# The joint of two transformer blocks: the order in which eight tiles are normed, turned and multiplied

## The chip, the cores and the metric

The kernel runs on one core of a Trainium2 chip. The metric is the device time of one execution in microseconds, the median of several executions.

## The reference, cut to what matters

Two blocks with different weights follow one another; x has 1024 rows of 1024 features. Only the joint is needed here: the end of the first block, and of the second block the norm and the columns of its input product that are called z, and b and a.

```python
def rmsnorm(x, w):
    xf = x.astype(jnp.float32)
    y = xf * lax.rsqrt(jnp.mean(xf * xf, axis=-1, keepdims=True) + EPS)
    return (y * w.astype(jnp.float32)).astype(x.dtype)

# end of first_block
    x = x + g_f * ec_moe(h2, w_router, w_gate, w_up, w_down)
    return rmsnorm(x, norm_final)

# start of second_block (rmsnorm_2 is the same norm)
    h = rmsnorm_2(x, norm_mix_w)
    proj = h @ w_in
    qa, ka, va, za, ba, aa, qb, kb, vb, ga, gb = jnp.split(proj, IN_SPLITS, axis=-1)
    ...
    oa = (rmsnorm_2(oa, gdn_norm_w) * jax.nn.silu(za)) ...
```

## The kernel before, in words

The joint is `join_blocks`, one program block for each engine, between `experts` (the first block's experts) and the features of the second block. The 1024 rows are eight tiles of 128 rows, and each step is done tile by tile.

For tile t the steps are these. SyncE loads its rows from the experts' sums in HBM (L1398 for tile 0 within `experts`, L1543 for the others). VectorE weighs them with the first norm's weights (`first`, L1615). ScalarE squares the rows and sums the squares (L1589), takes the root (`roots`, L1571), and squares and sums the weighed rows (L1594). VectorE inverts the root (L1619), scales the weighed rows, which gives x (L1622), and makes from both sums the mean square of x (L1624); these three are `second`. ScalarE takes its root (`roots2`, L1575). VectorE inverts it and norms x (`third`, L1629 and L1632). TensorE turns the normed tile in eight pieces by products with an identity (`turn`, L1678) into two banks of PSUM, those of even tiles apart from those of odd ones. ScalarE moves pieces 0 to 3 out (L1580) and VectorE pieces 4 to 7 (L1639), each times its columns of `norm_mix`, the weights of the second norm; both functions are called `turned_out`. TensorE then multiplies the turned tile with `w_z` (`gate`, L1689): eight products in the program, 16 records in the trace, with a result in bank t modulo 4. ScalarE applies silu to it (L1603), VectorE weighs it (L1668), and SyncE stores it.

The order on each engine is written out by hand, as a loop over t in which the steps of different tiles stand behind one another; each engine works its list from the top. Before, the loops of ScalarE and VectorE run over t = 0 to 10: the squares and `first` of tile t, the roots and `second` of tile t - 1, `third` of tile t - 2, `turned_out` of tile t - 3. ScalarE's silus stand behind the whole loop. TensorE turns tiles 0 and 1, and then multiplies tile 0, turns 2 and 3, multiplies 1, turns 4 and 5, multiplies 2, turns 6 and 7, multiplies 3 and all others. Behind product 5 stand the products for b and a with `w_ba` (L1706), and behind product 6 those that pick their rows (L1712).

Three waits bind this order on TensorE. A turning of tile t from tile 2 on waits until tile t - 2 has been moved out. A product waits for both copies of its own tile. A product from tile 4 on also waits until silu has read the bank that it writes:

```python
if t >= 4:
    pe.wait_ge(copied, t - 3)
```

SyncE's list in the joint is: seven tile loads, `norm_mix` (L1544), fourteen small constants, `w_ba`, two pieces of feature weights, the stores of x as tiles are scaled, `w_v` once all tiles are turned, and the stores of z.

Of the kernel before, what the change touches and what calls it, by code (L numbers as in the profile page):

```python
# [8 lines left out]
ALU = mybir.AluOpType  # L9
ACT = mybir.ActivationFunctionType  # L10
# [4 lines left out]
D = 1024  # L15
KD = D // P
# [26 lines left out]
NF2 = FF2 // P  # L43

# [1325 lines left out]
def experts(c, k, d):  # L1370
# [9 lines left out]
    with nc.Block(no_gpsimd_drain=True) as block:  # L1380
        @block.sync
        def _(sp):
# [13 lines left out]
            sp.dma_start(k.w_z[:, :, :], d["w_z"]).then_inc(k.w_z_in, 16)  # L1396
            sp.wait_ge(s["y_added"], 16 * NE)
# [128 lines left out]
def join_blocks(c, k, d, loads, x, xw, junk, stat, hT, w_z, w_ba, ring, ring_in, ba_rows, z, w_v, T, T3):  # L1526
# [7 lines left out]
    x_out, mix_in = [c.sem(f"x2_out{i}") for i in range(NT)], c.sem("norm_mix_in")  # L1534
# [4 lines left out]
    with nc.Block(no_gpsimd_drain=True) as block:  # L1539
        @block.sync  # L1540
        def _(sp):
            for t in range(1, NT):
                sp.dma_start(x[:, t, :], k.y_dram[P * t:P * t + P, :]).then_inc(k.tile_in[t], 16)  # L1543
            sp.dma_start(k.norm_mix[:, :], d["norm_mix"]).then_inc(mix_in, 16)  # L1544
# [21 lines left out]
        def _(act):  # L1566
# [17 lines left out]
            for t in range(NT + 3):  # L1584
                if t < NT:
                    act.wait_ge(k.tile_in[t], 16 * 3)
                    if t:
                        act.wait_ge(squared, t)
                    nc.scalar.activation(junk[:, 0, :], x[:, t, :], ACT.Square, scale=D ** -0.5, accum_out=stat[:, 0, t:t + 1]).then_inc(squared, 1)  # L1589
                    roots(t)  # L1590
                    act.wait_ge(weighed, t + 1)
                    if t:
                        act.wait_ge(weighed_sq, t)
                    nc.scalar.activation(junk[:, 1, :], xw[:, t, :], ACT.Square, scale=D ** -0.5, accum_out=stat[:, 3, t:t + 1]).then_inc(weighed_sq, 1)  # L1594
                if 1 <= t < NT + 1:
                    roots2(t - 1)
                if t >= 3:
                    if t == 3:
                        act.wait_ge(mix_in, 16)
                    turned_out(t - 3)  # L1600
# [11 lines left out]
        def _(dve):  # L1612
# [4 lines left out]
            def second(t):  # L1617
                dve.wait_ge(rooted, t + 1)
                nc.vector.reciprocal(stat[:, 2, t:t + 1], stat[:, 1, t:t + 1]).then_inc(inverted, 1)  # L1619
                dve.wait_ge(inverted, t + 1)  # L1620
                dve.wait_ge(weighed, t + 1)
                nc.vector.tensor_scalar(x[:, t, :], xw[:, t, :], stat[:, 2, t:t + 1], None, ALU.mult).then_inc(scaled, 1)  # L1622
                dve.wait_ge(weighed_sq, t + 1)
                nc.vector.scalar_tensor_tensor(stat[:, 4, t:t + 1], stat[:, 3, t:t + 1], stat[:, 2, t:t + 1], stat[:, 2, t:t + 1],  # L1624
                                               ALU.mult, ALU.mult).then_inc(passed, 1)

# [7 lines left out]
            def turned_out(t):  # L1634
                dve.wait_ge(turned, t + 1)
                if t == 0:
                    dve.wait_ge(mix_in, 16)
                for q in range(4, KD):
                    last = nc.vector.tensor_scalar(hT[:, q, P * t:P * t + P], turned_at(t, q), k.norm_mix[:, q:q + 1], None, ALU.mult)  # L1639
                last.then_inc(by_dve, 1)  # L1640
# [4 lines left out]
            for t in range(NT + 3):  # L1645
                if t < NT:
                    first(t)
                if 1 <= t < NT + 1:
                    second(t - 1)
                if 2 <= t < NT + 2:  # L1650
                    third(t - 2)
                if t >= 3:
                    turned_out(t - 3)
# [17 lines left out]
        def _(pe):  # L1671
# [21 lines left out]
            turn(1)  # L1693
            for t in range(NT):
                gate(t)
                if t < 3:
                    turn(2 * t + 2)
                    turn(2 * t + 3)
# [18 lines left out]
def first_experts(c, k, d):  # L1717
# [32 lines left out]
    k.w_z, k.w_z_in = c.area("w_z", F + 5680, KD, 512), c.kept_sem("w_z_in")  # L1750
    experts(c, k, d)
# [1713 lines left out]
def second_block(c, k, d, out):  # L3465
# [21 lines left out]
    k.norm_mix = put("norm_mix", KD)  # L3487
# [326 lines left out]
```

## Time and profile before

| | |
|---|---|
| median of 3 executions | 3216.71 us (3215.26 to 3219.42) |
| the profiled execution | 3216.84 us, span 3215.1 us |
| TensorE busy | 3044.6 us, 95% of the span |
| VectorE busy | 1534.7 us, 48% |
| ScalarE busy | 816.0 us, 25% |
| GpSimd busy | 832.8 us, 26% |

A row of the timeline begins with its start and its length in us from the span's start, then the engine (PE is TensorE's products, DVE VectorE, ACT ScalarE, POOL GpSimd, PEld TensorE's loads of weights), the line, the operation, what it writes and reads, and how many such follow (x16). In brackets stands how long the engine was idle before it, and what ended that. A table by stretch gives for each engine the busy time, and the clock that TensorE was granted: 1.00 is 2.4 GHz and 0.50 is 1.2 GHz.

### The profile page before, as it was taken

Reading aid. Unit: us, or ns where it says so; the run is one execution under the profiler, and the core shown is the slowest. Engines: PE = TensorE matmul, PEld = TensorE weight load, DVE = VectorE, ACT = ScalarE, POOL = GpSimd, SP = SyncE. Lnnn points to the kernel's source line nnn. Section 1 sums busy time; section 2 is a strip of 40 time slices with the busy share of each in tenths; the row PEclk is TensorE's granted clock in tenths of the full one; section 3 lists DMA queues with packets and bytes.
Section 4 is the critical chain, followed back from the end, with each engine's and each line's share of the span. In section 5 each row is a group of like instructions: output and inputs, shape, how many; then the busy total and the mean of one; then the engine's idle time right before and its main releaser. Section 6 shows DMA issues by size and latency. Waiting matters only on the chain. (4 is left out here: it accounts for less than half of the span.)

```text
span 3215.1 us, 36998 instructions
## 1 busy us (share of the span) xinstructions
PE 3044.6 (95%) x14522; PEld 1731.2 (54%) x14522; DVE 1534.7 (48%) x2532; ACT 816.0 (25%) x1658; POOL 832.8 (26%) x660
## 2 busy tenths in 40 slices
PE   7999999999949999799999998999998999999999
PEld 4457656665424444344456656444445666665444
DVE  2346537676451111524322465313768777775234
ACT  3226524543211111412212126211011222221001
POOL 0005401012100100023022215412616655561323
PEclk9999999999979999899999999999999999999999
DMA  7210000001287886501000130012211112117543
GB/s 296 79 53 29 1 27 1 26 2 55 79 345 304 333 337 242 189 32 39 30 24 28 53 138 2 33 40 79 88 69 42 77 79 79 66 53 276 172 128 137
DMA packets 72316, 334.57 MB, mean 104 GB/s; under 512 B 10960, under 2 KB 12496, under 8 KB 58320
## 3 DMA queue, kind: packets, MB, share of 16 engines
q1 hardware_dynamic: 67536, 315.42, 25.8%
q0 software_dynamic: 4608, 16.78, 2.1%
q8 instruction: 117, 1.92, 0.2%
q14 instruction: 55, 0.45, 0.0%
HBM read 283.92 MB, written 48.23 MB: 103 GB/s over the span
## 5 line engine op out<-in xcount | busy, mean ns | idle before, releaser
L3369 PE MATMUL banks<-down_ring,down_sums 128*128 128x512 f32 x440 | 191.1, 597 | 3.4 <-DVE down_ring L3396 3.4
L837 PE MATMUL banks<-kT_b,qT_b_and_w_out 96*128 96x512 f32 (+1 forms) x384 | 158.8, 523 | 3.7 <-ACT prob_b L899 2.4
L3071 PE MATMUL banks<-hT,ffn_raw 128*128 128x512 f32 x352 | 156.5, 598 | 2.4 <-PEq L2557 1.3
L329 PE MATMUL banks<-w_in,hT 128*128 128x512 f32 (+1 forms) x384 | 157.1, 567 | 1.2 <-PEq L157 1.2
L3187 DVE SCALAR_TENSOR_TENSOR ffn_acc<-ffn_u,s_ffn_taps,ffn_acc 128x1023 f32<-128x1023 f32 x88 | 131.6, 1505 | 30.4 <-ACT ffn_acc L3124 28.8
L730 POOL TENSOR_TENSOR prob<-prob,softmax_columns 128x640 f32<-128x640 f32 (+1 forms) x64 | 75.4, 1199 | 262.6 <-DVE softmax_columns L688 262.6
L3369 PEld LDWEIGHTS banks<-down_ring,down_sums 128*128 128x128 f32 x440 | 84.1, 191 | 110.1 <-issue 103.9
L1792 PE MATMUL banks<-hT,side_ring 128*128 128x512 f32 x256 | 126.6, 614 | 1.3 <-PEq L2344 1.3
L1439 PE MATMUL banks<-expert_wg,expert_xT 128*128 128x512 f32 x256 | 114.7, 602 | 2.3 <-ACT expert_xT L1476 1.7
L1518 DVE TENSOR_TENSOR expert_h<-banks,expert_silu 128x512 f32<-128x512 f32 x16 | 11.1, 691 | 219.2 <-ACT expert_silu L1485 219.2
L329 PEld LDWEIGHTS banks<-w_in,hT 128*128 128x128 f32 x384 | 71.9, 190 | 77.9 <-issue 77.9
L1455 PE MATMUL banks<-expert_wd,expert_hT 128*128 128x512 f32 x256 | 112.6, 592 | 1.2 <-DVE expert_y L1510 1.2
L1439 PE MATMUL banks<-expert_wu,expert_xT 128*128 128x512 f32 x256 | 112.5, 592 | 0.0
L874 DVE TENSOR_REDUCE softmax_columns_b<-banks 128x1 f32<-128x1280 f32 x64 | 95.4, 1490 | 33.2 <-PE banks L837 33.2
L3071 PEld LDWEIGHTS banks<-hT,ffn_raw 128*128 128x128 f32 x352 | 67.4, 192 | 79.3 <-issue 76.3
L899 ACT ACTIVATE prob_b<-banks,softmax_columns_b 128x1280 f32<-128x1280 f32 x64 | 84.9, 1327 | 96.5 <-DVE softmax_columns_b L874 96.5
L1416 POOL DMA_INDIRECT expert_sums<-expert_y,idxT x16 | 25.3, 1582 | 319.4 <-DVE expert_y L1510 319.4
L815 PE MATMUL banks<-ident,prob_b 128*128 128x128 f32 x640 | 104.7, 278 | 0.9 <-ACT probT_b L903 0.4
L815 PEld LDWEIGHTS banks<-ident,prob_b 128*128 128x128 f32 x640 | 76.5, 140 | 52.0 <-issue 44.7
L3089 PE MATMUL banks<-ffn_split_rows,ffn_split_sums 128*128 128x256 f32 x352 | 84.4, 383 | 3.6 <-ACT ffn_chain L3114 3.6
L2667 PE MATMUL banks<-hT,gate_ring 128*128 128x512 f32 x192 | 85.1, 592 | 0.7 <-PEq L609 0.7
L730 POOL TENSOR_TENSOR band_prob<-band_prob,band_cols 128x640 f32<-128x640 f32 (+4 forms) x64 | 61.7, 986 | 92.4 <-DVE band_cols L688 92.4
(625 smaller groups left out, 6118.6 us busy)
## 6 DMA issues: line engine op xcount, KB each, us to landing
down_ring<-in_w_down SPq DMA_DIRECT2D x132, 256.0 KB, 2.9
expert_wg<-in_w_gate SPq DMA_DIRECT2D x16, 2048.0 KB, 15.3
expert_wu<-in_w_up SPq DMA_DIRECT2D x16, 2048.0 KB, 20.7
expert_wd<-in_w_down SPq DMA_DIRECT2D x16, 2048.0 KB, 8.6
ffn_raw<-in_w_ffn SPq DMA_DIRECT2D x22, 1024.0 KB, 6.1
wmod_slab<-in_w_mod SPq DMA_DIRECT2D x6, 2048.0 KB, 8.0
act_rows<-ffn_acc SPq DMA_DIRECT2D x22, 512.0 KB, 2.6
act_rows<-act_rows SPq DMA_DIRECT2D x22, 512.0 KB, 8.2
```

The source lines that it names most:

```text
L329: last = nc.tensor.matmul(c.ps[:, base + a:base + b], h[:, q, :], k.w_in[i][:, q, 0:b - a], start=q == 0, stop=q == KD - 1)
L730: nc.gpsimd.tensor_tensor(prob[:, s % 3, e, 0:m], prob[:, s % 3, e, 0:m], col[:, s % 4, 0, e:e + 1].to_broadcast([P, m]), ALU.mult).then_i ...
L815: last = nc.tensor.transpose(turn_bank(u, i)[:, P * j:P * j + P], prob[:, u % 3, P * (a + j):P * (a + j) + P], k.ident[:, :])
L837: last = nc.tensor.matmul(scores(u)[:, a:b], heads[u // 2].q[u % 2], heads[u // 2].keys[u % 2][:, a:b], start=True, stop=True, skip_group_ ...
L874: nc.vector.reduce_max(st[:, 0, u % 2:u % 2 + 1], scores(u), AX.X, negate=True).then_inc(negmax, 1)
L1439: last = nc.tensor.matmul(c.bank(b), xT[:, e % 2, q, :], w[e % 3][:, q, :], start=q == 0, stop=q == KD - 1)
L1455: last = nc.tensor.matmul(c.bank(5 + half), hT[:, f, :], wd[e % 3][:, f, BANK * half:BANK * half + BANK], start=f == 0, stop=f == KF - 1)
L1792: last = nc.tensor.matmul(self.c.bank(6 + half), self.ring[:, f % 2, q, :], self.hT[:, q, BANK * half:BANK * half + BANK], start=q == 0, s ...
L2667: last = nc.tensor.matmul(product(g, m), wt[:, q, :], b[:, q, :], start=q == 0 and m != 2, stop=q == kt(g) - 1, skip_group_check=True)
L3071: last = nc.tensor.matmul(c.bank(fi), wt[:, q, :], x[:, q, :], start=q == 0 and m != 2, stop=q == 3, skip_group_check=True)
L3187: nc.vector.scalar_tensor_tensor(acc[:, fi, g, j:SEQ], u[:, g, fi, 0:SEQ - j], k.ffn_taps[:, (f * 2 + g) * 4 + 2 - j:(f * 2 + g) * 4 + 3 - j],
L3369: return nc.tensor.matmul(c.bank(4 * (p % 2) + t), stationary_of(s)[:, P * t:P * t + P], w[s % RING][:, 0, :], start=j == 0, stop=j == N - 1)
```

## The change

The change orders the joint anew; what is computed stays the same.

- Tile 0 goes through `first`, `second`, `third` (and its squares and `roots2` on ScalarE) before the other tiles begin. From then on each step of the loops takes `first` and the squares of tile t, `second`, `third` and `roots2` of tile t - 1, and `turned_out` of tile t - 2.
- In `second` the mean square of x is made before x is scaled.
- `norm_mix` is loaded in `experts`, behind `w_z`, under a semaphore of its own; its place in SBUF stays, and is now fixed by the constant `NORM_MIX`.
- TensorE turns tile 0 alone before the first product, tiles 1 and 2 behind product 0, 3 and 4 behind product 1, 5 and 6 behind product 2, and 7 behind product 3.

```diff
@@ experts, SyncE
             sp.dma_start(k.w_z[:, :, :], d["w_z"]).then_inc(k.w_z_in, 16)
+            sp.dma_start(k.norm_mix[:, :], d["norm_mix"]).then_inc(k.norm_mix_in, 16)
             sp.wait_ge(s["y_added"], 16 * NE)
@@ join_blocks, SyncE
                 sp.dma_start(x[:, t, :], k.y_dram[P * t:P * t + P, :]).then_inc(k.tile_in[t], 16)
-            sp.dma_start(k.norm_mix[:, :], d["norm_mix"]).then_inc(mix_in, 16)
             for dst, src in loads:
@@ join_blocks, ScalarE
-            for t in range(NT + 3):
...
+            squares(0)
+            roots2(0)
+            squares(1)
+            act.wait_ge(k.norm_mix_in, 16)
+            for t in range(2, NT + 2):
+                if t < NT + 1:
+                    roots2(t - 1)
                 if t < NT:
...
-                if 1 <= t < NT + 1:
-                    roots2(t - 1)
-                if t >= 3:
-                    if t == 3:
-                        act.wait_ge(mix_in, 16)
-                    turned_out(t - 3)
+                    squares(t)
+                turned_out(t - 2)
             for t in range(NT):
                 act.wait_ge(product, t + 1)
@@ join_blocks, VectorE
-            for t in range(NT + 3):
+            first(0)
+            second(0)
+            third(0)
+            first(1)
+            for t in range(2, NT + 2):
                 if t < NT:
                     first(t)
-                if 1 <= t < NT + 1:
+                if t < NT + 1:
                     second(t - 1)
-                if 2 <= t < NT + 2:
-                    third(t - 2)
-                if t >= 3:
-                    turned_out(t - 3)
+                    third(t - 1)
+                turned_out(t - 2)
@@ join_blocks, TensorE
             turn(0)
-            turn(1)
             for t in range(NT):
                 gate(t)
-                if t < 3:
-                    turn(2 * t + 2)
-                    turn(2 * t + 3)
+                for n in ((1, 2), (3, 4), (5, 6), (7,), (), (), (), ())[t]:
+                    turn(n)
                 if t == 5:
```

TensorE's list in the joint, before. A turning is x8 (`ident`, `x_weighed`), a product x8 (`w_z`); the first row is the turning of tiles 0 and 1.

```order
L1678 MATMUL banks<-ident,x_weighed 128x128 x16
L1689 MATMUL banks<-w_z,hT_9812 128x512 x8
L1678 MATMUL banks<-ident,x_weighed 128x128 x16
L1689 MATMUL banks<-w_z,hT_9812 128x512 x8
L1678 MATMUL banks<-ident,x_weighed 128x128 x16
L1689 MATMUL banks<-w_z,hT_9812 128x512 x8
L1678 MATMUL banks<-ident,x_weighed 128x128 x16
L1689 MATMUL banks<-w_z,hT_9812 128x512 x24
L1706 MATMUL banks<-hT_9812,w_ba 32x512 x16
```

The same list after the change, up to the same place.

```order
L1685 MATMUL banks<-ident,x_weighed 128x128 x8
L1696 MATMUL banks<-w_z,hT_9813 128x512 x8
L1685 MATMUL banks<-ident,x_weighed 128x128 x16
L1696 MATMUL banks<-w_z,hT_9813 128x512 x8
L1685 MATMUL banks<-ident,x_weighed 128x128 x16
L1696 MATMUL banks<-w_z,hT_9813 128x512 x8
L1685 MATMUL banks<-ident,x_weighed 128x128 x16
L1696 MATMUL banks<-w_z,hT_9813 128x512 x8
L1685 MATMUL banks<-ident,x_weighed 128x128 x8
L1696 MATMUL banks<-w_z,hT_9813 128x512 x16
L1711 MATMUL banks<-hT_9813,w_ba 32x512 x16
```

One turning has moved from ahead of product 0 to behind it, and the last turning from ahead of product 3 to between products 3 and 4.

ScalarE's list around the copy-out of tile 0, before: from `roots2` of tile 1 over the squares and root of tile 3 and `roots2` of tile 2 to the copy-out (`hT`).

```order
L1575 ACTIVATE join_stat<-join_stat,eps 128x1
L1589 ACTIVATE junk_9820,join_stat<-x_8446 128x1024
L1571 ACTIVATE join_stat<-join_stat,eps 128x1
L1594 ACTIVATE junk_9820,join_stat<-x_weighed 128x1024
L1575 ACTIVATE join_stat<-join_stat,eps 128x1
L1580 ACTIVATE hT_9812<-banks,s_norm_mix 128x128 x4
```

After, from `roots2` of tile 1 over the squares and root of tile 2 to the copy-out of tile 0.

```order
L1576 ACTIVATE join_stat<-join_stat,eps 128x1
L1589 ACTIVATE junk_9821,join_stat<-x_8446 128x1024
L1572 ACTIVATE join_stat<-join_stat,eps 128x1
L1594 ACTIVATE junk_9821,join_stat<-x_weighed 128x1024
L1581 ACTIVATE hT_9813<-banks,norm_mix 128x128 x4
```

The copy-out of tile 0 has moved up past the squares of one tile and one `roots2`; the squares of tiles 1 and 2 still stand ahead of it.

ScalarE's list at the end of the loop, before: the copy-outs of the last tiles, the table load and the silus (`z_rows`).

```order
L1575 ACTIVATE join_stat<-join_stat,eps 128x1
L1580 ACTIVATE hT_9812<-banks,s_norm_mix 128x128 x12
L1603 ACT_TABLE_LOAD
L1603 ACTIVATE z_rows<-banks 128x512 x6
L1606 ACTIVATE ba_rows<-banks 128x1024
```

The same place after.

```order
L1576 ACTIVATE join_stat<-join_stat,eps 128x1
L1581 ACTIVATE hT_9813<-banks,norm_mix 128x128 x8
L1608 ACT_TABLE_LOAD
L1608 ACTIVATE z_rows<-banks 128x512 x6
L1611 ACTIVATE ba_rows<-banks 128x1024
```

Two copy-outs instead of three stand behind the last root; the silu of product 0 still stands behind the copy-out of tile 7.

## Rows read from the trace of the kernel before

**Rows 1.** Busy time by stretch: length, PE, PEld, DVE, ACT, POOL, clock, DMA.

```profile
1319.80:1324.60 4.80, 3.74 (x16) 3.16 (x17) 4.16 (x11) 4.34 (x14) 0.00 (x0) 0.50 1.11 343
1324.60:1329.00 4.40, 4.40 (x6) 1.83 (x6) 4.33 (x11) 4.37 (x12) 0.00 (x0) 0.50 1.02 326
1333.70:1352.70 19.00, 19.00 (x81) 11.21 (x80) 13.41 (x38) 10.49 (x32) 0.00 (x0) 1.00 0.49 196
```

**Rows 2.** Timeline, the first tiles up to the turning of tile 0.

```profile
1313.93 1.04 ACT L1594 ACTIVATE junk<-x_weighed 128x1024 f32<-128x1024 f32 x1
...
1314.58 1.23 DVE L1615 TENSOR_TENSOR x_weighed<-x,tmp 128x1024 f32<-128x1024 f32 x1 [1.29 <-DMA x<-expert_sums]
1314.88 0.19 ACT L1594 ACTIVATION_READ_ACCUMULATOR junk<-x_weighed 128x1 f32 x1
1314.97 1.04 ACT L1589 ACTIVATE junk<-x 128x1024 f32<-128x1024 f32 x1
...
1315.92 0.75 DVE L1622 TENSOR_SCALAR x<-x_weighed,join_stat 128x1024 f32<-128x1024 f32 x1
...
1316.58 0.22 DVE L1624 SCALAR_TENSOR_TENSOR join_stat<-join_stat 128x1 f32<-128x1 f32 x1
...
1317.37 0.28 ACT L1575 ACTIVATE join_stat<-join_stat,eps 128x1 f32<-128x1 f32 x1
...
1319.03 0.76 DVE L1632 TENSOR_SCALAR x_weighed<-x,join_stat 128x1024 f32<-128x1024 f32 x1
...
1319.84 1.97 PE L1678 MATMUL banks<-ident,x_weighed 128*128 128x128 f32 x8 [18.73 <-DVE x_weighed L1632]
```

**Rows 3.** Timeline, the turning of tile 1 to the first product.

```profile
1322.83 1.97 PE L1678 MATMUL banks<-ident,x_weighed 128*128 128x128 f32 x8 [1.02 <-DVE x_weighed L1632]
...
1323.27 1.14 ACT L1580 ACTIVATE hT<-banks,s_norm_mix 128x128 f32<-128x128 f32 x4 [0.43 <-DMA s_norm_mix<-in_norm_mix]
...
1324.61 9.29 PE L1689 MATMUL banks<-w_z,hT 128*128 128x512 f32 x16
```

**Rows 4.** Timeline, turnings 2 and 3, copy-out of tile 2, product 1.

```profile
1333.74 1.91 PE L1678 MATMUL banks<-ident,x_weighed 128*128 128x128 f32 x16
...
1334.82 1.14 ACT L1580 ACTIVATE hT<-banks,s_norm_mix 128x128 f32<-128x128 f32 x4 [3.83 <-PE banks L1678]
...
1335.49 7.03 PE L1689 MATMUL banks<-w_z,hT 128*128 128x512 f32 x16
```

**Rows 5.** Timeline, copy-outs of tiles 6 and 7, products 3 to 5, silus.

```profile
1352.05 2.17 ACT L1580 ACTIVATE hT<-banks,s_norm_mix 128x128 f32<-128x128 f32 x8 [5.15 <-PE banks L1678]
...
1352.72 20.77 PE L1689 MATMUL banks<-w_z,hT 128*128 128x512 f32 x48
...
1354.24 1.28 ACT L1603 ACT_TABLE_LOAD   x1
...
1355.53 1.57 ACT L1603 ACTIVATE z_rows<-banks 128x512 f32<-128x512 f32 x3
```

**Rows 6.** Timeline of TensorE, starts behind idle times, and eight later products.

```profile
24.66 3.23 PE L144 MATMUL banks<-wmod_ring,silu_c 128*32 128x512 f32 x16 [2.99 <-DMA wmod_ring<-in_w_mod]
...
1396.72 5.37 PE L1922 MATMUL banks<-hT,feat_ring 128*128 128x512 f32 x8 [3.95 <-PEq L1539]
...
1401.93 3.60 PE L1922 MATMUL banks<-feat_rows,feat_w_sums 128*128 128x512 f32 x8
...
1627.58 0.67 PE L2227 MATMUL banks<-inv_gK,s_same 128*128 128x256 f32 x2 [3.23 <-PEq L2028]
...
2983.69 4.54 PE L3369 MATMUL banks<-down_ring,down_sums 128*128 128x512 f32 x6 [3.36 <-DVE down_ring L3396]
```

**Rows 7.** Busy time by stretch behind three of these starts, columns as before.

```profile
25.20:28.20 3.00, 3.00 (x18) 0.69 (x10) 0.26 (x1) 2.26 (x3) 0.00 (x0) 0.50 1.05 421
...
1627.60:1630.60 3.00, 3.00 (x28) 2.09 (x28) 0.07 (x1) 1.03 (x6) 0.00 (x0) 1.00 0.07 11
...
2984.50:2987.50 3.00, 3.00 (x5) 1.13 (x4) 2.25 (x4) 0.00 (x0) 0.00 (x0) 0.50 1.06 389
```

More of the change, by code:

```diff
@@ L43 @@
 NF2 = FF2 // P
+NORM_MIX = 2424
 class Chain:
@@ L1533, in join_blocks @@
     warmed = c.sem("join_warmed")
-    x_out, mix_in = [c.sem(f"x2_out{i}") for i in range(NT)], c.sem("norm_mix_in")
+    x_out = [c.sem(f"x2_out{i}") for i in range(NT)]
     rows_summed, ba_made, ba_out, ba_picked = c.sem("z_rows_summed"), c.sem("ba_made"), c.sem("ba_out"), c.sem("ba_picked")
@@ L1583, in _, with squares @@
             nc.scalar.activation(stat[:, 1, 0:1], k.eps[:, 0:1], ACT.Sqrt).then_inc(warmed, 1)
-            for t in range(NT + 3):
-                if t < NT:
[L1586 to L1594, printed above, removed]
-                if 1 <= t < NT + 1:
-                    roots2(t - 1)
-                if t >= 3:
-                    if t == 3:
-                        act.wait_ge(mix_in, 16)
-                    turned_out(t - 3)
+            def squares(t):
+                act.wait_ge(k.tile_in[t], 16 * 3)
+                if t:
+                    act.wait_ge(squared, t)
+                nc.scalar.activation(junk[:, 0, :], x[:, t, :], ACT.Square, scale=D ** -0.5, accum_out=stat[:, 0, t:t + 1]).then_inc(squared, 1)
+                roots(t)
+                act.wait_ge(weighed, t + 1)
+                if t:
+                    act.wait_ge(weighed_sq, t)
+                nc.scalar.activation(junk[:, 1, :], xw[:, t, :], ACT.Square, scale=D ** -0.5, accum_out=stat[:, 3, t:t + 1]).then_inc(weighed_sq, 1)
+            squares(0)
[5 more added lines that the diff above has]
+                    roots2(t - 1)
+                if t < NT:
+                    squares(t)
+                turned_out(t - 2)
             for t in range(NT):
@@ L1620, in second @@
                 dve.wait_ge(inverted, t + 1)
-                dve.wait_ge(weighed, t + 1)
-                nc.vector.tensor_scalar(x[:, t, :], xw[:, t, :], stat[:, 2, t:t + 1], None, ALU.mult).then_inc(scaled, 1)
                 dve.wait_ge(weighed_sq, t + 1)
@@ L1625, in second @@
                                                ALU.mult, ALU.mult).then_inc(passed, 1)
+                dve.wait_ge(weighed, t + 1)
+                nc.vector.tensor_scalar(x[:, t, :], xw[:, t, :], stat[:, 2, t:t + 1], None, ALU.mult).then_inc(scaled, 1)
             def third(t):
@@ L1636, in turned_out @@
                 if t == 0:
-                    dve.wait_ge(mix_in, 16)
+                    dve.wait_ge(k.norm_mix_in, 16)
                 for q in range(4, KD):
@@ L1750, in first_experts @@
     k.w_z, k.w_z_in = c.area("w_z", F + 5680, KD, 512), c.kept_sem("w_z_in")
+    k.norm_mix, k.norm_mix_in = c.area("norm_mix", NORM_MIX, KD), c.kept_sem("norm_mix_in")
     experts(c, k, d)
@@ L3486, in second_block @@
     k.pick4, k.pick8 = loaded("pick4", 4), loaded("pick8", 8)
-    k.norm_mix = put("norm_mix", KD)
+    assert at[0] == NORM_MIX
+    at[0] += KD
     k.conv_taps, k.ffn_taps = loaded("conv_taps", 12 * 4), loaded("ffn_taps", 2 * NF2 * 4)
```

## The prediction, made before the changed kernel ran

> **What bounds the kernel now.** I began with the busy shares of the page: TensorE is busy 95% of the span, so only its holes and its stretches at the lower clock can be won or lost. The join lies near 1311 to 1397 us, and the table by stretch shows where it is TensorE that is late. From 1319.8 to 1324.6 it works 3.74 of 4.80 us at the granted clock 0.50 (1.2 GHz). It then stays at 0.50 until 1329.0. From 1333.7 to 1352.7 it is busy 19.00 of 19.00 us at 1.00 (2.4 GHz) [rows 1]. So the hole lies ahead of the first product, and behind that the work is already dense.
>
> The timeline then says what the start waits for. VectorE starts the second tile's weighting at 1314.58, after 1.29 us of waiting for the load, and so leaves the first tile's scaling lying till 1315.92. ScalarE squares tile 1 (1314.97) before the second root of tile 0 (1317.37). Tile 0 is normed from 1319.03 and turned from 1319.84 [rows 2]. Tile 1 is turned from 1322.83, ScalarE moves turned tile 0 out at 1323.27 after 0.43 us of waiting for `norm_mix`, and the first product starts at 1324.61 [rows 3]. Nothing else in this block can pay much: its last products follow one another on TensorE.
>
> **The first tile.** No arithmetic is added; I follow the new order with the old durations. The square of weighted tile 0 starts at 1313.93 as before, and its sum is read by 1315.07. Then come the product of the statistics (0.22) and the second root (0.28), ended near 1315.6. VectorE's scaling (0.75) lies beside that root and ends near 1316.0. A reciprocal of one column (taken as 0.2, an estimate from the 0.22 of the other one-column step) and the norm (0.76) follow, and turning 0 starts near 1316.9 [rows 2], against 1319.84: 2.9 us earlier.
>
> The first product doesn't get these 2.9 us. It waits until both engines have moved turned tile 0 out, and on ScalarE that copy stands behind all squares of tiles 1 and 2. VectorE weighs tile 1 only behind norm 0, from 1316.8 to 1318.0 (1.23). ScalarE squares it by 1319.3 (1.04 and 0.19). The statistics (0.22) and second root of tile 1 (0.28) end near 1319.75. ScalarE's set for one tile, two squares, two reads and a root, took 2.40 us from 1314.97 to 1317.37 [rows 2], so tile 2's is done near 1322.15. The copy-out takes 1.14, and about 0.1 passes till TensorE starts [rows 3]. The first product thus starts near 1323.4 instead of 1324.6: **-1.2 us**. Moving the `norm_mix` load is part of this: it issues while the experts run, frees a place in SyncE's queue behind the tile loads, and takes away the 0.43 us of waiting, which in the new order would have been hidden anyway. Its own issue costs nothing, being ahead of a queue that waits for the experts' sums.
>
> The length of the first product I leave at what it was, 1324.61 to 1333.74, 9.1 us, of which 4.4 are at the low clock [rows 1, 3, 4]. Turning 1 no longer runs just ahead of it, so TensorE comes to it from some 4 us of idleness. The low stretch after the start at 1396.72 bounds it from below: eight records there take 5.37 us, against 3.60 for eight later ones [rows 6], a loss of 1.8 us where the first product lost 9.1 - 16 x 0.43 = 2.2 (0.43 is 20.77 us for 48 records [rows 5]). From above: before, the clock rose 6.2 us behind the start of turning 1, and 6.2 us of low clock would lose 3.1. So **0, between -0.4 and +0.9**.
>
> **Turnings between products.** Turning 1 now stands behind product 0 and product 1 needs it. Behind product 0, before, two turnings start at 1333.74 and product 1 starts 1.75 us later [rows 4]. Now product 1 also waits for the copy-out of the first of the pair: 1.08 from turning to copy, 1.14 for the copy, 0.1 to start, 2.3 in all. That is **+0.6 us**. From product 2 on every product's tile was turned a product earlier, so the wait doesn't return. The norms just keep up: VectorE's steps for a tile (1.23, 0.2, 0.22, 0.75, 0.2, 0.76 and a copy-out of 1.1) add to 4.5 us and overlap a little, so two tiles take some 8.5, against 6.9 + 1.75 = 8.6 us from product to product. I take 0, at most +0.3.
>
> **The last turning.** Tile 7 is turned alone, behind product 3 instead of ahead of it. Product 4 writes the bank of product 0, so it waits for ScalarE's silu of product 0, and that instruction stands behind the copy-out of tile 7 and a table load. Before, copies 6 and 7 ran from 1352.05 to 1354.22 during product 3, the table load followed (1.28), then the silus (1.57 for three), while products 3 to 5 went on as one piece of 48 records in 20.77 us [rows 5]. So silu 0 ended near 1356.1, over 3 us before product 4 needed the bank. Now, counted from the end of product 3: 1.08 till the copy starts, 1.14 copy, 1.28 load, 0.5 silu, 0.1 to start, 4.1 us in which TensorE does only 0.95 us of turning (half of 1.91 [rows 4]). That is **+4.1 us** with a hole of some 3.2 us. What stands behind the hole on TensorE is all the rest of the block: products 4 to 7, the `w_ba` products and the picking. VectorE's sums of the turned rows begin some 7 us later and still lie beside the products; `w_v`, whose load waits for the last turning, has its first reader in a later stage (L1946). Both cost nothing.
>
> After such a hole the clock matters. I looked up the ten starts of TensorE behind an idle time of 2.6 to 4.0 us, the first at 24.66 (2.99), the last at 2983.69 (3.36); nine were followed by 0.50, as the stretches from 25.2 and 2984.5 are, and only the one at 1627.58 (3.23) stayed at 1.00 [rows 6, 7]. One low stretch costs 1.8 us by the feature products above. I take **+1.7 us**; the ends are 0 and 3.4, two such stretches.
>
> The Trainium skill, page "TensorE: Matmul & The Clock Gate", section "What's actually happening", says that the window in which activity is judged runs freely and doesn't restart with the program's work, so equal holes may or may not cost. By its falling well here the sum would lack 1.7 us, 3220.3. The rows agree, since holes of nearly one size went both ways.
>
> The same skill, page "ScalarE: Activation LUTs", section "What ACT_TABLE_LOAD costs", gives a switch of tables some 1.38 us of drain beyond the load. With that the hole would be 4.6 us and the time an estimated 3223.4. No such gap is in this trace, where the silu starts at 1355.53 behind a load of 1.28 us from 1354.24 [rows 5], so I go by the row.
>
> **Sum.** -1.2 + 0 + 0.6 + 4.1 + 1.7 = +5.2 us. The profiled execution took 3216.84 us (span 3215.1), 0.1 from the median 3216.71, so it stands for the median: 3222.0. A change under 0.2%, 6.4 us, can hardly be told from none: same means 3210.3 to 3223.2.
>
> **The rivals.** *The clock holds over the hole.* For it speaks the start at 1627.58, against it the other nine. 3220.3; chance 0.23, above one in ten since this hole is at the shorter end and its place in time moves from run to run.
>
> *Slower beyond 0.2%: the clock takes more than one low stretch.* Product 0 starts cold without turning 1 ahead, and product 4 may need two low stretches. Were product 0 low to its end, at half the rate of its 16 x 0.43 us, it would take 13.8 us instead of 9.1, +4.7: 3226.7. It decides once the low stretches of the two last 2.5 us longer together than I took, since half of that is lost. The bounds +0.9 and +1.7 above give 3224.6. For it speaks that the old warm-up lasted 6.2 us from turning 1; against it the short one at 1396.72. Chance 0.20.
>
> *The hole doesn't come, and the change does what its words say.* It needs silu 0 ahead of copy 7; ScalarE's order speaks against it. Without the hole, -1.2 + 0.6 + 0.95 = +0.4: 3217.2; chance 0.03. Even if product 0 followed turning 0 with its copy alone, near 1320.1, the gain is 4.5 us, 3212.3. Faster by over 0.2% has no mechanism; 0.02.
>
> **How the numbers follow.** The forecast 3222.0 has 0.52 and its own range is 3221 to 3223.2. With the two nearest rivals' bounds and some us of scatter between executions the range is 3218.2 to 3224.6. Faster 0.02, same 0.78, slower 0.20.
>
> **What would show it.** Turning 0 near 1316.9 and product 0 near 1323.4, with ScalarE's copy as releaser; product 1 some 2.3 us behind turning 1; turning 7 alone, then TensorE idle some 3.2 us on ScalarE's silu with the table load right ahead of it, and a clock of 0.50 behind. I am wrong if product 4 follows turning 7 at once, if product 0 starts before 1321, or if later tiles are waited for.

## The result, and the profile after

The changed kernel took 3225.53 us in the median of 10 executions (3218.98 to 3228.11), against 3216.13 us before (10 executions, 3214.34 to 3219.42): a ratio of 1.0025, 95% interval 1.0016 to 1.0033. It is slower, by 9.4 us. That is somewhat beyond the 0.2% up to which I had called it the same, though the interval reaches below that; the median lies 0.9 us above the end of the range. Seven of the executions lie between 3225.1 and 3228.1, with a mean granted clock of 0.975 to 0.977; three lie between 3219.0 and 3220.7, with 0.979 or 0.980. The profiled execution took 3225.08 us, with a span of 3223.2.

The join can be measured by itself, from ScalarE's table load with which it begins to the first feature product behind it. The first row is the beginning before; the feature product of before stands at 1396.72 [rows 6].

```profile
1311.16 1.28 ACT L1583 ACT_TABLE_LOAD   x1 [17.67 <-PEq L86]
```

The timeline of the changed kernel, from the beginning of the join to the feature products (start, length, engine, line; in brackets the idle time and what ended it):

```profile
1309.24 1.28 ACT L1584 ACT_TABLE_LOAD   x1 [17.84 <-PEq L87]
...
1315.05 1.97 PE L1685 MATMUL banks<-ident,x_weighed 128*128 128x128 f32 x8 [16.02 <-DVE x_weighed L1637]
...
1319.07 1.12 DVE L1644 TENSOR_SCALAR hT<-banks,norm_mix 128x128 f32<-128x128 f32 x4
...
1320.33 1.12 ACT L1581 ACTIVATE hT<-banks,norm_mix 128x128 f32<-128x128 f32 x4
...
1321.55 9.96 PE L1696 MATMUL banks<-w_z,hT 128*128 128x512 f32 x16 [4.53 <-ACT hT L1581]
...
1331.35 1.91 PE L1685 MATMUL banks<-ident,x_weighed 128*128 128x128 f32 x16
...
1333.70 7.11 PE L1696 MATMUL banks<-w_z,hT 128*128 128x512 f32 x16 [0.44 <-ACT hT L1581]
...
1357.87 1.04 PE L1685 MATMUL banks<-ident,x_weighed 128*128 128x128 f32 x8
...
1358.94 1.14 ACT L1581 ACTIVATE hT<-banks,norm_mix 128x128 f32<-128x128 f32 x4 [5.66 <-PE banks L1685]
...
1360.10 1.28 ACT L1608 ACT_TABLE_LOAD   x1
...
1361.40 2.07 ACT L1608 ACTIVATE z_rows<-banks 128x512 f32<-128x512 f32 x4
...
1362.14 17.01 PE L1696 MATMUL banks<-w_z,hT 128*128 128x512 f32 x32 [3.23 <-ACT z_rows L1608]
...
1379.08 3.64 PE L1711 MATMUL banks<-hT,w_ba 128*32 128x512 f32 x32
...
1402.40 4.08 PE L1928 MATMUL banks<-hT,feat_ring 128*128 128x512 f32 x5 [3.96 <-PEq L1541]
```

They answer to [rows 2 to 5]. Tile 0 is turned 5.8 us into the join instead of 8.7. Product 0 follows only at 1321.55, behind 4.53 us in which TensorE waits for ScalarE's copy. Turning 7 stands alone at 1357.87; behind it come the copy (1358.94), the table load (1360.10) and the silus (1361.40), and then product 4, behind 3.23 us of idleness. That is the hole that the prediction worked out as some 3.2 us.

What the clock did behind it, from the table by stretch (length, busy time of PE, PEld, DVE, ACT and POOL, then the clock):

```profile
1357.90:1361.40 3.50, 1.01 (x9) 0.77 (x7) 2.36 (x5) 2.43 (x6) 0.00 (x0) 1.00 0.43 108
1361.50:1368.20 6.70, 6.06 (x7) 2.52 (x8) 6.67 (x4) 1.96 (x4) 0.00 (x0) 0.50 0.58 247
1368.30:1379.00 10.70, 10.70 (x26) 4.52 (x24) 3.98 (x6) 0.60 (x1) 0.00 (x0) 1.00 0.33 123
1402.50:1405.70 3.20, 3.20 (x4) 1.38 (x5) 0.00 (x0) 0.00 (x0) 3.12 (x3) 0.50 0.00 0
1634.60:1637.80 3.20, 3.20 (x24) 2.00 (x21) 0.42 (x1) 1.75 (x8) 0.72 (x1) 0.50 0.02 3
1818.90:1822.10 3.20, 3.20 (x10) 1.70 (x9) 1.37 (x2) 0.00 (x0) 0.16 (x1) 0.50 0.88 309
```

The clock falls to 0.50 some 0.6 us before product 4 starts and stays there for 6.7 us. The last two rows lie far behind the join; at these two places the clock was up before ([rows 7] for the first).

The parts of the join, each as a difference of starts in the two profiles (before, products 3 to 5 are one row of 48 records, so the end of product 3 is put 16 records of 0.43 us behind its start):

| part | before | after | difference | predicted |
|---|---|---|---|---|
| beginning to product 0 | 13.45 | 12.31 | -1.14 | -1.2 |
| product 0 | 9.13 | 9.80 | +0.67 | 0 (-0.4 to +0.9) |
| turning behind it to product 1 | 1.75 | 2.35 | +0.60 | +0.6 |
| product 1 to the end of product 3 | 24.15 | 24.17 | 0 | 0 |
| end of product 3 to product 4 | 0 | 4.27 | +4.27 | +4.1 |
| products 4 and 5 | 13.77 | 16.94 | +3.17 | +1.7 |
| `w_ba` products to the feature products | 23.31 | 23.32 | 0 | 0 |
| the join | 85.56 | 93.16 | **+7.60** | **+5.2** |

Ahead of the join the profiled execution of the changed kernel was 1.92 us shorter. That is no more than scatter: in five profiles of kernels that are alike up to there (before, and four of the experiments on it below) the join begins between 1308.77 and 1312.08. From the first feature product to the end the changed kernel took 1820.8 us instead of 1818.4. The predicted sum had nothing for that stretch.

### The profile page after: what moved, and what is told of

Same layout as the page of the kernel before. It is cut to its first block and busy times, and to the rows that moved or that the text cites. A ratio compares the mean times of both kernels' runs of the same rounds, so it can differ in the third digit from the quotient of the medians.

```text
span 3223.2 us, 36998 instructions
## 1 busy us (share of the span) xinstructions
PE 3046.8 (95%) x14522; PEld 1729.5 (54%) x14522; DVE 1537.1 (48%) x2532; ACT 816.2 (25%) x1658; POOL 835.5 (26%) x660
## 3 DMA queue, kind: packets, MB, share of 16 engines
q8 instruction: 117, 1.92, 0.2%
## 5 line engine op out<-in xcount | busy, mean ns | idle before, releaser
L3402 DVE TENSOR_TENSOR down_ring<-down_ring 128x512 f32<-128x512 f32 x49 | 39.8, 817 | 97.4 <-DMA down_ring<-in_w_down 97.1
```

## Experiments

The theory was that the hole ahead of product 4 and the clock behind it are the loss, with an early copy of tile 0 missed. Its rivals put the loss on the colder first product, on the new orders of ScalarE and VectorE, or behind the join. In the table "join" is the length as above and "behind" the time from the first feature product to the end of the span, both from one profile; the median is over 7 to 11 executions, the ratio is to the kernel before on the same chip. "Low" is how long the clock records of that profile show 0.50 behind the join, up to TensorE's last product; "clock" is the mean granted clock of all executions of the kernel (for the kernel before, of 31 on one chip; 0.9786 and 0.9783 on two others).

| kernel | join | behind | low | profiled, us | median, us | ratio (95%) | clock |
|---|---|---|---|---|---|---|---|
| before | 85.56 | 1818.4 | 41 | 3216.84 | 3216.13 | 1 | 0.9785 |
| changed | 93.16 | 1820.8 | 48 | 3225.08 | 3225.53 | 1.0025 (1.0016 to 1.0033) | 0.9770 |
| silu 0 ahead of copy 7 | 86.57 | 1821.7 | 48 | 3219.24 | 3219.43 | 1.0011 (1.0002 to 1.0020) | 0.9773 |
| old turnings | 83.14 | 1824.8 | 55 | 3221.15 | 3217.10 | 1.0003 (0.9994 to 1.0012) | 0.9775 |
| hole filled | 90.10 | 1821.0 | 48 | 3222.55 | 3222.98 | 1.0023 (1.0013 to 1.0033) | 0.9776 |
| early load alone | 85.56 | 1818.7 | 41 | 3215.95 | 3215.06 | 0.9997 (0.9988 to 1.0007) | 0.9784 |
| silu 0 and copy 0 ahead | 83.43 | 1820.9 | 48 | 3216.12 | 3218.14 | 1.0006 (0.9997 to 1.0016) | 0.9771 |
| before, 8 turnings added | 86.47 | 1821.1 | 48 | 3218.05 | 3220.32 | 1.0013 (1.0004 to 1.0022) | 0.9776 |
| before, 16 added | 87.22 | 1817.3 | 34 | 3217.49 | 3217.49 | 1.0000 (0.9991 to 1.0009) | 0.9795 |
| before, 24 added | 88.08 | 1812.7 | 24 | 3214.72 | 3218.63 | 1.0011 (1.0002 to 1.0020) | 0.9790 |
| changed, two later holes filled | 93.14 | 1818.1 | 34 | 3223.15 | 3224.68 | 1.0026 (1.0015 to 1.0038) | 0.9781 |
| before, the same two filled | 85.68 | 1821.1 | 44 | 3218.33 | 3216.40 | 0.9999 (0.9990 to 1.0008) | 0.9787 |
| silu 0, copy 0, end of join filled | 83.41 | 1814.7 | 27 | 3210.78 | 3209.35 | **0.9981 (0.9972 to 0.9990)** | 0.9814 |
| the same, two later holes filled too | 83.40 | 1818.3 | 38 | 3212.67 | 3215.13 | 0.9996 (0.9987 to 1.0005) | 0.9796 |

The length of the join repeats: the old one took 85.56 and 85.68 us in two profiles, the changed one 93.16 and 93.14. "Behind" does not, and it goes with "low": 1812.7 us where the clock was low for 24 us, 1824.8 where it was low for 55, the others in between. What differs there, with the same work but for the fillings, is thus the clock. A "clock" lower by 0.001 is some 6.4 us more at 0.50, worth up to 3.2 us (an estimate: a thousandth of the span, twice, at half the rate). One profile is one execution: that of the old turnings lies 4 us above its median, that with 24 turnings 4 us below.

### The silu of product 0 ahead of the last copy-out

```diff
-                turned_out(t - 2)
-            for t in range(NT):
-                act.wait_ge(product, t + 1)
-                nc.scalar.activation(z[:, t], ...
+                if t == NT + 1:
+                    silu(0)
+                turned_out(t - 2)
+            for t in range(NT):
+                if t:
+                    silu(t)
```

The function `silu(t)` holds the two lines taken out of the last loop.

> The changed kernel with one edit: on ScalarE the silu of product 0, and with it the table load, stands ahead of the copy-out of tile 7 instead of behind it. Theory A (the hole ahead of product 4 and the low clock behind it are the loss): product 4 follows turning 7 at once, no low clock behind it, the join, from its first instruction on ScalarE to the first feature product, takes some 86.8 us instead of 93.2, and the time is about 3217.5 us, ratio to before 1.000 to 1.001. Theory B (the colder first product and the wait of product 1 carry the loss, or something behind the join): the time stays at 3223 to 3226 us, 1.002 to 1.003.

The timeline of this kernel at the place of the hole, and the clock there:

```profile
1353.20 1.28 ACT L1598 ACT_TABLE_LOAD   x1
1354.50 0.60 ACT L1598 ACTIVATE z_rows<-banks 128x512 f32<-128x512 f32 x1
1358.84 1.14 ACT L1581 ACTIVATE hT<-banks,norm_mix 128x128 f32<-128x128 f32 x4 [3.75 <-PE banks L1691]
```

```profile
1357.77 1.04 PE L1691 MATMUL banks<-ident,x_weighed 128*128 128x128 f32 x8
1358.64 13.90 PE L1702 MATMUL banks<-w_z,hT 128*128 128x512 f32 x32
```

```profile
1358.70:1372.40 13.70, 13.70 (x33) 5.84 (x32) 13.12 (x13) 3.20 (x8) 0.00 (x0) 1.00 0.55 204
```

Moved by one place in ScalarE's list, the table load and silu 0 lie beside product 3, where ScalarE has time. Product 4 follows turning 7 at once, products 4 and 5 take 13.9 us at the clock 1.00, and the join is 86.57 us, as theory A had it (86.8). So the hole and the clock behind it made up 6.6 of the join's 7.6 us. The median fell by 6.1 us, but it stands 2 us higher than A said; in the profile the stretch behind the join took 1821.7 us instead of 1818.4.

### TensorE's old order with the rest of the change

```diff
             turn(0)
+            turn(1)
             for t in range(NT):
                 gate(t)
-                for n in ((1, 2), (3, 4), (5, 6), (7,), (), (), (), ())[t]:
-                    turn(n)
+                if t < 3:
+                    turn(2 * t + 2)
+                    turn(2 * t + 3)
```

> The changed kernel with TensorE's old order: turnings 0 and 1 ahead of product 0, then 2 and 3, 4 and 5, 6 and 7; the new orders of ScalarE and VectorE and the early load stay. Theory A (the moved turnings are the loss, the new order of the norms gains some 1 us): product 0 starts 12.3 us into the join, product 1 follows its pair after 1.75 us, no hole before product 4; the join takes 84.4 us against 85.6 before, the time is about 3215 us, ratio 0.9995. Theory B (the new orders of ScalarE and VectorE lose): the join stays at 90 us or more, time above 3220.

TensorE's timeline at the start:

```profile
1317.29 1.97 PE L1685 MATMUL banks<-ident,x_weighed 128*128 128x128 f32 x8 [16.22 <-DVE x_weighed L1637]
1321.46 1.97 PE L1685 MATMUL banks<-ident,x_weighed 128*128 128x128 f32 x8 [2.20 <-DVE x_weighed L1637]
1323.80 8.00 PE L1696 MATMUL banks<-w_z,hT 128*128 128x512 f32 x16 [0.37 <-issue]
1331.63 1.91 PE L1685 MATMUL banks<-ident,x_weighed 128*128 128x128 f32 x16
1333.38 7.03 PE L1696 MATMUL banks<-w_z,hT 128*128 128x512 f32 x16
```

Product 0 starts 12.32 us into the join, the same as with the new turnings (12.31). So turning 1 had room ahead of product 0 while TensorE waited for the copy, and moving it away won nothing. Product 1 follows its pair after 1.75 us, and there is no hole. The join takes 83.1 us, 2.4 less than before. Theory A had 84.4; product 0 took 7.8 us here instead of 9.1, for it ran less of its time at the low clock (granted clock 0.88 in the mean from 1323.8 to 1331.6, before 0.76 from 1324.6 to 1333.7). With the new orders of ScalarE and VectorE the join is shorter, so theory B falls. The time, 3217.1, is higher than A's 3215: behind the join the profile was at 0.50 for 55 us instead of 41, and over all executions the clock was lower too (0.9775 for 0.9785).

### The hole filled with turnings that nobody reads

```diff
                     turn(n)
+                if t == 3:
+                    pe.wait_ge(by_act, NT - 1)
+                    pe.wait_ge(by_dve, NT - 1)
+                    for i in range(24):
+                        nc.tensor.transpose(turned_at(NT - 2, i % KD), k.ident[:, :], k.ident[:, :])
```

> The changed kernel with 24 turnings of the identity behind turning 7, into banks that nobody reads, some 2.9 us of work at the high clock in the place of the hole; the result is the same. The wait of product 4 for silu 0 stays as it is. Theory A: product 4 still starts 4.2 us behind the end of product 3, but the clock stays at 1.00 behind it, products 4 and 5 take 13.8 us instead of 16.9; the join takes some 90 us, the time is about 3221 us, ratio 1.0012 to 1.0018. Theory B (the clock falls for another reason, or the clock is not what the wait costs beyond itself): products 4 and 5 still take 16 to 17 us and the time stays at 3225 us.

```profile
1359.21 2.78 PE L1708 MATMUL banks<-ident 128*128 128x128 f32 x24
1362.61 13.97 PE L1696 MATMUL banks<-w_z,hT 128*128 128x512 f32 x32 [0.61 <-ACT z_rows L1608]
1376.51 1.07 PE L1716 MATMUL banks<-hT,w_ba 128*32 128x512 f32 x8
```

Product 4 starts 4.27 us behind the end of product 3, as in the changed kernel (1358.34 to 1362.61), but products 4 and 5 take 13.90 us instead of 16.94. So the idle time, and not the wait as such, brought the clock down, and the two prices are told apart: 3.3 us of waiting beyond turning 7's own work, 3.0 us of clock. The join (90.10) is as expected. These prices are read from the profiles: the whole kernel's time, ratio 1.0023, can't be told from that of the changed kernel (1.0025).

### The early load alone

```diff
             sp.dma_start(k.w_z[:, :, :], d["w_z"]).then_inc(k.w_z_in, 16)
+            sp.dma_start(k.norm_mix[:, :], d["norm_mix"]).then_inc(k.norm_mix_in, 16)
...
-            sp.dma_start(k.norm_mix[:, :], d["norm_mix"]).then_inc(mix_in, 16)
```

> The kernel before with one part of the change alone: the weights of the second norm are loaded during the experts. Theory A: the copies of tile 0 no longer wait 0.43 us for that load, product 0 starts some 0.4 us earlier, the join takes 85.1 to 85.6 us; the time is 3215.7 to 3216.2 us, which can't be told from before. Theory B (the early load is what disturbs, by its place in SyncE's queue or its address): over 3219 us.

The copy-out of tile 0 no longer waits, and yet product 0 starts 13.74 us into the join, 0.3 later than before, for VectorE waited longer for the rows of tile 1 (1.58 us, in [rows 2] 1.29):

```profile
1313.70 1.23 DVE L1616 TENSOR_TENSOR x_weighed<-x,tmp 128x1024 f32<-128x1024 f32 x1 [1.58 <-DMA x<-expert_sums]
```

The join is 85.56 us as before, and the time can't be told from before. The early load does no harm and hides what was nearly hidden.

### The copy-out of tile 0 moved ahead as well

The silu of product 0 stays moved, and in addition:

```diff
             act.wait_ge(k.norm_mix_in, 16)
+            turned_out(0)
             for t in range(2, NT + 2):
...
-                turned_out(t - 2)
+                if t > 2:
+                    turned_out(t - 2)
@@ VectorE
             third(0)
             first(1)
+            turned_out(0)
             for t in range(2, NT + 2):
...
-                turned_out(t - 2)
+                if t > 2:
+                    turned_out(t - 2)
```

> The changed kernel with the silu of product 0 ahead of the copy-out of tile 7, and with the copy-out of tile 0 ahead of the squares of tile 2 on ScalarE and ahead of the norm of tile 1 on VectorE. Theory A (the copy's place in ScalarE's order is what kept the first product from the early turning): product 0 starts 9.3 us into the join instead of 12.3, the join takes 83 to 85 us instead of 93.2 (85.6 before); with nothing lost behind the join the time is 3213 to 3215 us, ratio 0.999 to 0.9997. Theory B (what follows the join loses time when its end moves against TensorE's clock): the join is as short, but from the first feature product to the end some 1821 us or more are taken instead of 1818.4, and the time is 3216 to 3218 us. Theory C (the first product can't start earlier, since a norm or a load is late): the join takes 86 us or more.

```profile
1315.79 1.97 PE L1695 MATMUL banks<-ident,x_weighed 128*128 128x128 f32 x8 [16.14 <-DVE x_weighed L1645]
1319.18 9.86 PE L1706 MATMUL banks<-w_z,hT 128*128 128x512 f32 x16 [1.43 <-ACT hT L1581]
1328.88 1.91 PE L1695 MATMUL banks<-ident,x_weighed 128*128 128x128 f32 x16
...
1393.41 5.16 PE L1938 MATMUL banks<-hT,feat_ring 128*128 128x512 f32 x8 [3.95 <-PEq L1541]
```

Product 0 starts 9.2 us into the join instead of 12.3, as theory A had it. But the edit moves two copies. In the changed kernel ScalarE's copy of tile 0, behind the squares of tile 2, ended at 1321.45, and VectorE's, behind the norm of tile 1, at 1320.19. So ScalarE's place alone kept at most 1.3 of these 3.1 us from the product; the rest needed both copies moved. The join falls to 83.43 us. The time does not follow, and theory B's sign is there: 1820.9 us behind the join in the profile, and a lower clock over all executions (0.9771, before 0.9786).

### Before, with the end of the join moved

```diff
                     last.then_inc(ba_picked, 1)
+                    for i in range(8):
+                        nc.tensor.transpose(c.ps[:, 7 * BANK + P * (i % 4):7 * BANK + P * (i % 4) + P], k.ident[:, :], k.ident[:, :])
```

and the same with 16 and with 24.

> The kernel before with 8 turnings of the identity ahead of the last product of the join, 0.95 us of TensorE's time that nobody needs; the result is the same. It moves everything behind the join by that much. Theory A (what lies behind the join doesn't care when it begins): 1818.4 us from the first feature product to the end as before, time +0.95, about 3217.1 us. Theory B (a hole behind the join costs clock or not by when it comes): from the first feature product to the end 1820 us or more, with new low stretches near 1627 and 1813 us, and a time of 3218.5 to 3221 us. Which of the three delays shows it, B doesn't say.

> The kernel before with 16 such turnings, 1.9 us. Theory A: 1818.4 us behind the join, time about 3218.1 us. Theory B: 1820 us or more behind the join at one or two of the three delays, with new low stretches near 1627 and 1813 us, and there a time of 3219.5 to 3222 us.

> The kernel before with 24 such turnings, 2.8 us. Theory A: 1818.4 us behind the join, time about 3219 us. Theory B: 1820 us or more behind the join at one or two of the three delays, with new low stretches near 1627 and 1813 us, and there a time of 3220.5 to 3223 us.

With 8 turnings added the join grows by 0.9 us and the median by 4.1. Its table by stretch shows the same two places as the changed kernel, each at 0.50:

```profile
1627.10:1630.30 3.20, 3.20 (x23) 2.00 (x20) 0.42 (x1) 1.75 (x8) 0.72 (x1) 0.50 0.02 3
1811.40:1814.60 3.20, 3.20 (x10) 1.70 (x9) 1.38 (x2) 0.00 (x0) 0.26 (x1) 0.50 0.90 320
```

Before, the first of them stayed at 1.00 behind its idle time of 3.23 us [rows 6, 7], and the second behind 2.27 us:

```profile
1811.05:1816.00 4.95, 4.95 (x33) 3.84 (x34) 2.76 (x4) 0.00 (x0) 1.95 (x2) 1.00 0.83 281
```

With 24 turnings the clock stays at 1.00 in both (TensorE starts there at 1631.28 and 1814.74), and the profiled execution is 2.1 us *shorter* than before in spite of 2.5 us more work:

```profile
1631.30:1636.30 5.00, 5.00 (x47) 3.31 (x48) 0.60 (x2) 2.89 (x14) 0.73 (x1) 1.00 0.02 3
1814.80:1819.80 5.00, 5.00 (x34) 3.89 (x35) 2.75 (x4) 0.00 (x0) 2.02 (x2) 1.00 0.89 304
```

Its other executions reach up to 3223.7, and its median is 3218.63. By the medians theory A fails with 8 turnings only (3220.32, expected 3217.1); with 16 and 24 they lie within 0.6 us of it. The clock speaks against it: over all executions it was 0.9776 with 8 turnings, 0.9795 with 16 and 0.9786 before, and unchanged work behind the join took 1812.7 to 1821.1 us in these profiles, with 24 to 48 us at 0.50. That the delay itself decides this is shown by the median for 8 turnings alone; the join's own beginning scatters by 3 us, more than the delays. The Trainium skill, page "TensorE: Matmul & The Clock Gate", section "What's actually happening", says that the window in which activity is judged runs freely; that one idle time of 3.23 us keeps the clock in one kernel and loses it in another agrees with it.

### The two later holes filled

```diff
             turn(NT - 1)
+            pe.wait_ge(exponents, 1)
+            for i in range(22):
+                nc.tensor.transpose(c.bank(7)[:, P * (i % 4):P * (i % 4) + P], k.ident[:, :], k.ident[:, :])
...
                 fill.multiply(pe, (i, "fin"))
+            pe.wait_ge(wt_out, NT)
+            for i in range(14):
+                nc.tensor.transpose(bank(NT - 1, 0)[:, P * (i % 2):P * (i % 2) + P], k.ident[:, :], k.ident[:, :])
```

> The changed kernel with turnings of the identity in two holes of TensorE behind the join, at the end of the stage of L2028 (22, some 2.6 us) and at the end of the stage of L2180 (14, some 1.6 us); the result is the same. Theory A (the changed kernel loses some 3 us behind the join because the clock falls in these two holes, which it did not in the profile before): the low stretches near 1634 and 1819 us go, from the first feature product to the end 1817.5 to 1818.5 us are taken instead of 1820.8, the join stays at 93.2, the time is 3222 to 3223.5 us, ratio 1.0018 to 1.0022. Theory B (the two stretches have no part in it): time 3225 to 3226 us.

> The kernel before with the same two fillings, as a control. Theory A: the clock was up in these holes already in most executions, so 1818.4 us behind the join as before and a time of 3215 to 3216.5 us, with fewer executions above 3219. Theory B (the fillings cost by themselves): over 3217.5 us.

In the changed kernel the two low stretches went, and the profile has 1818.1 us behind the join instead of 1820.8. But it has a new low stretch elsewhere:

```profile
1630.00:1640.00 10.00, 9.17 (x79) 6.65 (x78) 4.39 (x8) 3.50 (x16) 1.44 (x3) 1.00 0.08 28
1815.00:1824.00 9.00, 7.91 (x52) 5.81 (x51) 4.16 (x7) 0.69 (x1) 2.08 (x2) 1.00 0.74 237
1884.70:1887.90 3.20, 3.20 (x5) 1.30 (x4) 3.13 (x6) 0.30 (x1) 0.00 (x0) 0.50 0.39 115
```

The median fell by 0.85 us only, to 3224.68, and the ratio not at all, so theory A's 3222 to 3223.5 was missed; theory B's 3225 is nearer. Nor are the two holes all that parts the first two profiles. Counted from the first feature product, what follows each of the two begins some 1.6 us later than before; a later start (2491.84) gave back 1.7 us and another (2990.75) took 1.0. The 2.4 us are the balance of at least four places. On the kernel before the fillings did nothing to the median (3216.40), though its profile took 1821.1 us behind the join without a low stretch in these two holes.

### The end of the join filled, and all three

To the kernel with silu 0 and copy 0 ahead:

```diff
                     last.then_inc(ba_picked, 1)
+            for i in range(30):
+                nc.tensor.transpose(c.ps[:, 7 * BANK + P * (i % 4):7 * BANK + P * (i % 4) + P], k.ident[:, :], k.ident[:, :])
```

> The kernel with the silu of product 0 and the copy-out of tile 0 moved ahead, as above, and 30 turnings of the identity behind the last product of the join, where TensorE waits some 4 us for the stores. Theory A: the join takes 83.4 us as without them, the first eight feature products take 3.5 us instead of 5.2 to 5.4 at the clock 1.00, and the time is 1.7 us less, 3216.4. Theory B (what is won there moves the later holes against the clock, and they give or take more than it): 3212.5 to 3214.5, or 3218 and more.

> The same with the two later holes filled as well. Theory A (each hole that is filled keeps the clock and saves its low stretch, whatever the time at which it comes): no low stretches at the end of the join nor near 1625 and 1810 us, from the first feature product to the end 1816 us or less, time 3213 to 3214.5 us, ratio 0.999 to 0.9995, better than both kernels. Theory B (fillings only move the loss to other holes): 3216 us or more.

The end of the join in the first of the two:

```profile
1390.14 3.44 PE L1731 MATMUL banks<-ident 128*128 128x128 f32 x30
1394.27 3.67 PE L1940 MATMUL banks<-hT,feat_ring 128*128 128x512 f32 x8 [0.69 <-PEq L1541]
```

```profile
1380.50:1400.00 19.50, 18.81 (x79) 11.01 (x78) 1.39 (x2) 2.01 (x4) 5.66 (x5) 1.00 0.07 27
1622.00:1630.00 8.00, 6.22 (x50) 3.93 (x51) 2.24 (x5) 3.49 (x16) 1.60 (x3) 1.00 0.01 2
1806.00:1814.00 8.00, 6.76 (x42) 4.90 (x43) 4.61 (x7) 0.00 (x0) 2.08 (x2) 1.00 0.84 267
```

TensorE turns the identity while the stores of z land, and the feature products start at the full clock: eight take 3.67 us instead of 5.16 without the filling. In this profile both later holes kept the clock too, with nothing in them. The median is 3209.35 us, ratio 0.9981 (0.9972 to 0.9990): this kernel beats both. It is better than either theory said (3216.4, or 3212.5 to 3214.5): in the profiles 6.2 us are won behind the join (1814.7 instead of 1820.9), of which 1.5 are the feature products; behind the join the clock was low for 27 us instead of 48. Why so many later starts kept the clock here isn't shown, but the mean over its eleven executions agrees (0.9814, the highest of all kernels). With those holes filled as well the median is 3215.13. Its two filled holes keep the clock, but some 10 us behind 1907.7 are low. The same place is low for as long before (1912.6 to 1922.6), while the kernel without these two fillings has some 3 us there. The last two rows are of that kernel:

```profile
1622.00:1630.00 8.00, 7.88 (x68) 4.61 (x70) 0.85 (x2) 3.50 (x16) 3.26 (x5) 1.00 0.01 2
...
1907.70:1917.70 10.00, 9.42 (x43) 6.25 (x45) 4.81 (x24) 6.86 (x19) 3.55 (x6) 0.50 0.54 211
...
1909.30:1912.50 3.20, 3.20 (x16) 2.11 (x16) 1.69 (x11) 2.61 (x7) 0.38 (x2) 0.50 0.67 220
1912.70:1920.00 7.30, 5.46 (x46) 3.85 (x48) 4.90 (x20) 5.56 (x15) 3.45 (x6) 1.00 0.43 181
```

Theory A of that run (3213 to 3214.5) is thus not borne out, and theory B (3216 or more) isn't either. The two holes had kept their clock without the fillings, so the fillings saved nothing there, and the time at 0.50 elsewhere rose.

## Why the prediction was right or wrong

**Product 0.** Right: -1.14 us for -1.2, and for the reason given, ScalarE's copy behind the squares of two tiles; it ended last, at 1321.45. The prediction didn't say that VectorE's copy came only 1.26 us ahead of it; moving both brought the other 3.1 us. The length of product 0 was taken as unchanged and rose by 0.67 us, within its bounds; the clock during it was 0.71 in the mean (1321.6 to 1331.3), before 0.76.

**Turnings between products.** Right: +0.60 us for +0.6, and later products weren't waited for. With the old turnings the wait is gone.

**The last turning.** Right in place, order and size: +4.27 us for +4.1, with an idle time of 3.23 us released by ScalarE's silu behind the table load. Moving that silu by one place removes it. The rival without a hole fell. No drain beyond the load stood in the trace: the silu starts at 1361.40 behind a load of 1.28 us from 1360.10, so the estimate with the Trainium skill's drain (page "ScalarE: Activation LUTs", section "What ACT_TABLE_LOAD costs") came nearer to the time by chance only.

**The clock behind the hole.** The mechanism was right and the size off: +3.17 us measured in products 4 and 5 for +1.7, though inside my ends of 0 and 3.4. I had priced one low stretch by the feature products. But here the clock fell while the rest of the hole was still running, and stayed at 0.50 for 6.7 us. The trace of before had such a case among the ten starts that the prediction went by, after 3.62 us of idleness:

```profile
2483.32 2.07 PE L3089 MATMUL banks<-ffn_split_rows,ffn_split_sums 128*128 128x256 f32 x4 [3.62 <-ACT ffn_chain L3114]
...
2483.50:2489.00 5.50, 5.50 (x13) 4.31 (x14) 5.43 (x4) 3.62 (x4) 2.58 (x2) 0.50 0.00 0
```

TensorE works there for over 5.5 us at 0.50, which would lose some 2.8 us, an estimate at half the rate. The price was taken from the milder case. The rival "slower beyond 0.2%", at chance 0.20, is the case that came: more than one low stretch at product 4, and a longer one at product 0. These two, 0.67 and 1.5 us beyond the sum, are 2.1 of the 2.4 us by which the join missed.

**Behind the join.** This step failed by not being there. I let the loss of the join pass through to the end unchanged, and the profile shows 2.4 us more behind it. The experiments show that such a part exists with unchanged work, and that it goes with the time at 0.50. Which starts pay in a typical execution isn't settled: filling the two holes that paid in the profile took only 0.85 us from the median. For the size there are two estimates. By the medians it is the remainder, some 2 us beyond the join's 7.6. By the clock of all executions, 0.9770 for 0.9785, the changed kernel is at 0.50 for some 10 us more; 6.7 of them are the stretch at product 4, so some 3 us lie elsewhere, worth up to 1.6.

## What to carry to other kernels

Moving a step earlier gains only what the next engine's list lets through: look up in the order what stands ahead of the consumer, here a copy behind another tile's squares and a silu behind another tile's copy. The idle time of 3.2 us here cost itself and nearly as much again for the clock, and cheap work nobody reads, put into such a wait, saved the second part at two places in the profiles (3.0 and 1.5 us); at two other places it changed nothing that the medians show. When a kernel is full of holes of that size, differences of some 0.2% after a change at one place can come from holes at another; the mean granted clock of all executions, and a delay put in on purpose as a control, show how large that share is.

## What the runs showed of the hardware that I had not expected

- Equal holes don't cost the same: behind 3.23 us of idleness at the start of the stage behind L2028 the clock was 1.00 before and 0.50 in the changed kernel and in the one with 8 turnings added. The second hole, 2.27 us before and 2.26 in the other two, went the same way.
- Behind the hole ahead of product 4 the low stretch lasted 6.7 us, though TensorE worked 6.06 of it; behind the start of the feature products, after a longer idle time of 3.96 us, only some 3.2 us were low. With the old turnings, after the same 3.96 us, all of 1394.6 to 1400.5 was at 0.50, and the eight products took 6.69 us instead of 5.36.
- One microsecond of extra work (8 turnings) cost 4.1 us in the median, and twice that work (16 turnings) can't be told from none (ratio 1.0000); the granted clock over all executions was 0.9776 and 0.9795, before 0.9786.
